# Two modulation panels of the first merge on VectorE, and the first experts' gate products between their gathers

### Which function is being tuned?

```python
ml = split(silu(c) @ w_ada + b_ada, 6)            # 24 panels of 512 columns: the modulation
hl = modulate(rmsnorm(x_lat), ml[0], ml[1])
pl = hl @ w_in                                    # mixers' inputs and the gate logits
# o_att, o_hy, o_lru: three token mixers on pl
g = sigmoid(gate_logits)                          # three gates of width 2048
m = g0 * (o_att @ w_a) + g1 * (o_hy @ w_h) + g2 * (o_lru @ w_l)
x_lat = x_lat + ml[2] * (m @ w_out)
fl = modulate(rmsnorm(x_lat), ml[3], ml[4])
# 16 experts in 4 groups, 2 of one group for each token
for e in range(16):
    act = silu(fl @ w_gate[e]) * (fl @ w_up[e])
    y = y + combine[:, e:e + 1] * (act @ w_down[e])
x_lat = x_lat + ml[5] * y
```

### What does the change do?

The two modulation panels of the first merge are made by `mac_add_up` on VectorE, from slots 4 to 7 of the ring. As VectorE can't count `ring_out` for them, TensorE does it in `ring_read`, with four small products after all sixteen multiply-adds of the panel. The branch chunks now lie in slots 0 to 3, so the high-part buffers and the waits for them change. The eight first gathers are issued two at a time, ahead of each quarter of the first gate products; the read of the number of rounds comes two groups later.

```diff
-        FIRST_BRANCH = {12: (2, 0, 11), 13: (2, 1, 12), 14: (2, 6, 17), 15: (2, 7, 18)}
+        FIRST_BRANCH = {12: (2, 0, 11), 13: (2, 1, 12), 14: (2, 2, 12), 15: (2, 3, 17)}
...
-            for q in range(2):
+            for q in range(4):
                 load(T_MERGE + 2, q, w_br[q])
             for q in range(4):
-                load(T_MERGE + 2, 2 + q, w_ada[4 * A_MERGE + 4 + q])
-            for q in range(2, 4):
-                load(T_MERGE + 2, 4 + q, w_br[q])
+                load(T_MERGE + 2, 4 + q, w_ada[4 * A_MERGE + 4 + q])
...
+            def ring_read(a):
+                pe.wait_ge(mac_used, 16 * (a - A_DVE + 1))
+                pe.wait_ge(ada_copied, START + A_DVE)
+                for _ in range(4):
+                    mm(PS[:, 6, 0:1], ones, ones[:, 0:1]).then_inc(ring_out, 1)
...
-                ada_panel(A_MERGE, T_MERGE + 1, 4)
+                ring_read(A_MERGE)
                 pe.wait_ge(gate_sig, 3)
                 pe.wait_ge(operand_lo, 2)
                 for j, (q0, tiles) in enumerate(BRANCHES):
-                    rows(2 * j, q0 if j == 0 else 4 + q0, q0, inputs_hi[j], inputs_lo[j], tiles,
-                         weave=lambda q: ada_turn(A_MERGE) if j == 0 and q == 0 else None)
-                    if j == 0:
-                        ada_panel(A_MERGE + 1, T_MERGE + 2, 2)
-                    if j == 1:
-                        ada_turn(A_MERGE + 1)
+                    rows(2 * j, q0, q0, inputs_hi[j], inputs_lo[j], tiles,
+                         weave=lambda q: mac_columns(A_MERGE) if j == 0 and q == 0 else None)
+                ring_read(A_MERGE + 1)
+                mac_columns(A_MERGE + 1)
...
-            for v in range(8):
-                if v % 2 == 0:
-                    pe.wait_ge(tok_split, v + 2)
-                gather(0, v if v >= 2 else None, v)
-            pe.wait_ge(acc_done, START + 8)
-            pe.wait_ge(route_ready, 1)
-            nr = pe.value_load(rounds_i[0:1, 0:1], min_val=1, max_val=MAX_ROUNDS)
+            def first_gathers(q):
+                for v in (2 * q, 2 * q + 1):
+                    if v % 2 == 0:
+                        pe.wait_ge(tok_split, v + 2)
+                    gather(0, v if v >= 2 else None, v)
 
             def group(it, now, first=False):
-                pe.wait_ge(acc_done, START + it * 24)
+                if first:
+                    first_gathers(0)
+                else:
+                    pe.wait_ge(acc_done, START + it * 24)
...
                         for q in range(4):
+                            if first and p == 0 and part == 0:
+                                if q < 3:
+                                    first_gathers(q + 1)
+                                pe.wait_ge(acc_done, START + 2 * q + 2)
...
             split(T_MERGE, FIRST_BRANCH[12])
             split(T_MERGE, FIRST_BRANCH[13])
-            ada_copy(A_MERGE, T_MERGE + 1, 8)
             split(T_MERGE, FIRST_BRANCH[14])
             split(T_MERGE, FIRST_BRANCH[15])
-            ada_copy(A_MERGE + 1, T_MERGE + 2, 6)
-            for i in range(2):
-                split(T_LATER, split_waits(i))
+            for i, free in ((0, -4), (1, -6)):
+                split(T_LATER, (0, i, free))
...
+            def mac_add_up(a, q, chunk):
+                used_up = a * 16 + (4 * q - 16 * A_DVE)
+                if q == 0:
+                    dve.wait_ge(mac_row, a + (START - A_DVE))
+                for k in range(4):
+                    s, acc = silu_c[:, 4 * q + k, 0:1], mac[:, k % 2]
+                    if q == 0 and k < 2:
+                        ins = dve.tensor_scalar(acc, chunk[:, k], s, None, ALU.mult)
+                    else:
+                        dve.wait_ge(mac_used, used_up + (k - 1))
+                        ins = dve.scalar_tensor_tensor(out=acc, in0=chunk[:, k], scalar=s, in1=acc, op0=ALU.mult, op1=ALU.add)
+                    ins.then_inc(mac_used, 1)
+                if q == 3:
+                    dve.wait_ge(mac_used, used_up + 4)
+                    dve.wait_ge(ada_turned, a + START)
+                    dve.tensor_tensor(arow[:, :], mac[:, 0], mac[:, 1], ALU.add).then_inc(mac_row, 1)
+
+            def mac_ring_chunk(a, q, turn):
+                dve.wait_ge(ring_in[4 + q], (turn + 1) * 16)
+                mac_add_up(a, q, ring[:, 4 + q])
...
+            mac_ring_chunk(A_MERGE, 0, T_MERGE + 1)
             early_low(42)
+            mac_ring_chunk(A_MERGE, 1, T_MERGE + 1)
             early_low(43)
+            mac_ring_chunk(A_MERGE, 2, T_MERGE + 1)
             split_operand(1, mix_lo, proj[:, 0:12, :], mix_hi)
             split_operand(2, hv_lo, hv, hv_hi)
+            mac_ring_chunk(A_MERGE, 3, T_MERGE + 1)
             split(0, 0)
             split(1, 1)
-            split(2, 6)
-            ada_add(A_MERGE)
-            split(3, 7)
+            split(2, 2)
+            mac_add(A_MERGE)
+            mac_ring_chunk(A_MERGE + 1, 0, T_MERGE + 2)
+            split(3, 3)
             merge(0, 0, T_MERGE + 2, 2)
+            mac_ring_chunk(A_MERGE + 1, 1, T_MERGE + 2)
+            mac_ring_chunk(A_MERGE + 1, 2, T_MERGE + 2)
             split(4, 0)
-            ada_add(A_MERGE + 1)
-            merge(0, 1, T_MERGE + 2, 7)
+            merge(0, 1, T_MERGE + 2, 3)
+            mac_ring_chunk(A_MERGE + 1, 3, T_MERGE + 2)
             split(5, 1)
-            merge(0, 2, T_MERGE + 2, 8)
+            merge(0, 2, T_MERGE + 2, 4)
+            mac_add(A_MERGE + 1)
```

More of the change, by code:

```diff
@@ L317, in build @@
         A_MAC = A_MERGE + 2
+        A_DVE = A_MERGE
         def moe_slot(position):
@@ L380, in load_mac @@
                         if a >= 2:
-                            sp.wait_ge(mac_used, 4 * (a - 1))
+                            sp.wait_ge(mac_used, 4 * (4 * (A_MAC - A_DVE) + a - 1))
                         sp.dma_start(mac_ring[a % 2].rearrange("p a n -> p (a n)"), w_ada[4 * A_MAC + a]).then_inc((mac_in0, mac_in1)[a % 2], 16)
@@ L398, in _ @@
                 if c >= 2:
-                    sp.wait_ge(mac_used, 4 * (20 + c + 1))
+                    sp.wait_ge(mac_used, 4 * (4 * (A_MAC - A_DVE) + 20 + c + 1))
                 load_expert(c, w_exp[c])
@@ L463, in ada_turn, with mac_columns @@
                 last.then_inc(ada_turned, 1)
-            def mac_columns(a, count):
-                pe.wait_ge(mac_row, START + count)
+            def ring_read(a):
[3 more added lines that the diff above has]
+                    mm(PS[:, 6, 0:1], ones, ones[:, 0:1]).then_inc(ring_out, 1)
+            def mac_columns(a):
+                pe.wait_ge(mac_row, a + (START - A_DVE + 1))
                 pe.wait_ge(ada_added, START + a)
@@ L791, in weave_rows @@
                     if j == 2 and q == 1:
-                        mac_columns(n * 2 + A_MERGE, n * 2 - 1)
+                        mac_columns(n * 2 + A_MERGE)
                 for j in range(3):
@@ L801, in merge_part @@
                     rows(2 * j, 4 + q0, first + (12 + q0), inputs_hi[j], inputs_lo[j], tiles)
-                mac_columns(n * 2 + (A_MERGE + 1), n * 2)
+                mac_columns(n * 2 + (A_MERGE + 1))
             pe.wait_ge(nar_first, START + 6)
@@ L973, in _ @@
             group(1, 1)
+            pe.wait_ge(route_ready, 1)
+            nr = pe.value_load(rounds_i[0:1, 0:1], min_val=1, max_val=MAX_ROUNDS)
             with pe.Fori(1, nr * 2) as h:
@@ L1411, in shifted_low, with mac_add @@
                                              in1=both_hi[kt // 8][:, kt % 8, s], op0=ALU.add, op1=ALU.subtract).then_inc(both_low, 1)
+            def mac_add_up(a, q, chunk):
[17 more added lines that the diff above has]
+                mac_add_up(a, q, ring[:, 4 + q])
+            def mac_add(a):
+                dve.wait_ge(ada_turned, START + a + 1)
+                lo, hi = PARAM_AT["b_ada"]
+                bias = par[:, lo:hi].rearrange("p (k b) -> p k b", b=2)
+                dve.tensor_tensor(mod[:, bass.ds(a * 4, 4), 0:1], PS[:, 7, 0:4].unsqueeze(2),
+                                  bias[:, bass.ds(a * 4, 4), 0:1], ALU.add).then_inc(ada_added, 1)
             def streams(q):
@@ L1659, in mac_chunk @@
             def mac_chunk(n, t):
-                count = n * 8 + (t - 8)
                 dve.wait_ge((mac_in0, mac_in1)[t % 2], n * 64 + (16 * (t // 2 + 1) - 64))
[L1663 to L1683, removed]
+                mac_add_up(n * 2 + (A_MERGE + t // 4), t % 4, mac_ring[t % 2])
             def split_operand(count, low, x, high):
```

### Where does the old version spend its time?

One profiled execution on the slowest core, in us unless ns is written; L12 is line 12 of the kernel. 1 busy time (PEld: TensorE's weight loads), 2 busy tenths in 40 slices (PEclk: granted clock), 3 DMA queues, 4 the chain that ended last, 5 costly groups with the idle time before them and its releaser, 6 DMA issues.

```text
span 1435.0 us, 18705 instructions
## 1 busy us (share of the span) xinstructions
PE 1352.1 (94%) x7408; PEld 920.2 (64%) x7408; DVE 739.5 (52%) x1215; ACT 419.6 (29%) x448; POOL 0.2 (0%) x4
## 2 busy tenths in 40 slices
PE   5798999999999999999999999979999999998896
PEld 1255777788887777888888899953443443443443
DVE  4554348865666647667676776461341331322224
ACT  2343248744433233424434333211001000000004
POOL 0000000000000000000000000000000000000000
PEclk9799999999999999999999999979999999999999
DMA  9988656655554368777867785609999999999994
GB/s 366 416 313 348 261 224 238 236 219 220 206 211 174 118 248 361 285 278 263 312 249 285 266 346 183 234 26 423 419 422 419 420 422 421 421 420 422 421 421 166
DMA packets 59561, 434.08 MB, mean 303 GB/s; under 512 B 6624, under 2 KB 6688, under 8 KB 7456
## 3 DMA queue, kind: packets, MB, share of 16 engines
q1 hardware_dynamic: 58176, 421.55, 74.6%
q10 hardware_dynamic: 1312, 11.50, 2.0%
HBM read 430.93 MB, written 2.10 MB: 302 GB/s over the span
## 4 chain that ended last, share of the span: by engine, by line
PE 78%; DMA 8%; DVE 8%; ACT 4%; issue 2%; ACTq 0%; SPq 0%; DVEq 0%
PE ps L439 76%; DMA ring<-w_exp 5%; DMA norm_x<-ctx_t 2%; DMA ring<-w_ada 1%; DVE ring_r L1403 1%; ACT arena_r L1217 1%; ACT arena L1140 1%; DVE kvx L1915 1%; PE ps L689 0%; PE ps L462 0%; DVE arena L1505 0%; DVE spec L1869 0%; DVE arena L1502 0%; DVE spec L1699 0%; DVE kvx L1696 0%
## 5 line engine op out<-in xcount | busy, mean ns | idle before, releaser
L439 PE MATMUL ps<-norm_x_r,ring_r 128*128 128x256 f32 x640 | 185.8, 290 | 1.0 <-ACT proj L1197 1.0
L1657 DVE TENSOR_TENSOR ring_r<-ring,arena_r 128x2048 fp32r<-128x2048 f32 x52 | 118.9, 2289 | 99.7 <-ACT arena_r L1217 85.9
L439 PE MATMUL ps<-arena_r,proj_r 128*128 128x256 f32 (+1 forms) x720 | 153.5, 316 | 5.2 <-DVE kvx L1915 5.2
L439 PE MATMUL ps<-ring_r,norm_x_r 128*128 128x512 f32 x384 | 152.0, 396 | 1.0 <-DVE proj L1555 1.0
L439 PEld LDWEIGHTS ps<-arena_r,proj_r 128*128 128x128 f32 x720 | 113.5, 192 | 33.3 <-issue 19.5
L439 PE MATMUL ps<-arena_r,norm_x_r 128*128 128x512 f32 x432 | 133.2, 389 | 0.0
L439 PEld LDWEIGHTS ps<-norm_x_r,ring_r 128*128 128x128 f32 x640 | 123.3, 193 | 4.1 <-issue 2.0
L1217 ACT ACTIVATE arena_r<-ring 128x2048 fp32r<-128x2048 f32 x42 | 80.3, 1915 | 128.9 <-PE ps L439 120.2
L439 PE MATMUL ps<-ring,norm_x 128*64 128x512 f32 x352 | 100.8, 597 | 5.7 <-DMA ring<-w_exp 4.5
L439 PEld LDWEIGHTS ps<-arena_r,norm_x_r 128*128 128x128 f32 x432 | 81.1, 188 | 16.8
L439 PE MATMUL ps<-ring,spec 128*64 128x512 f32 x328 | 89.9, 596 | 1.6 <-DMA norm_x<-w_exp 1.2
(11 more groups left out here) (317 smaller groups left out, 2379.5 us busy)
## 6 DMA issues: line engine op xcount, KB each, us to landing
ring<-w_exp SPq DMA_DIRECT2D x125, 1024.0 KB, 17.6
ring<-w_in SPq DMA_DIRECT2D x80, 1024.0 KB, 5.0
ring<-w_ada SPq DMA_DIRECT2D x72, 1024.0 KB, 9.6
norm_x<-w_exp SPq DMA_DIRECT2D x34, 1024.0 KB, 16.4
ring<-w_br SPq DMA_DIRECT2D x16, 1024.0 KB, 4.9
ring<-w_out SPq DMA_DIRECT2D x16, 1024.0 KB, 4.9
con<-w_exp SPq DMA_DIRECT2D x16, 1024.0 KB, 17.6
lru_m<-w_exp SPq DMA_DIRECT2D x16, 1024.0 KB, 18.3
```

Of the source, the lines that this page charges most:

```text
L439: return pe.matmul(o, l, r, start=start, stop=stop, **kw)
L1657: dve.tensor_tensor(ring_r[:, slot], ring[:, slot], w_hi[HIGH_OF[slot]], ALU.subtract).then_inc(split_lo, 1)
```

### How long did it take before?

| what | before |
|---|---|
| median of 3 runs | 1434.47 us |
| the profiled execution: its time, its span | 1436.8 us, 1435.0 us |
| TensorE busy, weight loads, VectorE, ScalarE | 94%, 64%, 52%, 29% |
| share of the chain that ended last: TensorE, DMA, VectorE, ScalarE | 78%, 8%, 8%, 4% |
| 500 to 575 us: products of `ring` with `silu_c` (two panels) | 64 records, 7.3 us busy |
| weight loads of `arow` in the later merges' column products | 48 in six panels, median 192 ns |
| VectorE's addition of a panel's two sums to `arow` | 0.69 us |
| DMA share, 950 to 960, 960 to 970, 970 to 980 us | 0.00, 0.41, 1.01 |
| DMA share and rate, 1000 to 1400 us | 1.01, 421 GB/s |
| granted clock, 940 to 950, 950 to 960, 960 to 970 us | 0.50, 1.00, 0.83 |
| the span in 40 slices, TensorE | `5798999999999999999999999979999999998896` |
| the span in 40 slices, VectorE | `4554348865666647667676776461341331322224` |

### Faster or slower?

Change in run time: +0.68%.

The changed kernel takes 1442.70 us (median of 7 runs, 1440.93 to 1446.42), the kernel before 1434.48 us over 7 runs: ratio 1.0068, 95% interval 1.0054 to 1.0082. It is slower by some 8 to 10 us. The time lies above the range that was given.

What follows compares the result with a forecast made beforehand. The prediction took TensorE's order to set the pace in the first merge and the DMA at the experts. It summed 7.5 us lost and 9 us gained to 1433.0 us, range 1428.0 to 1438.5.

Steps and rivals of the forecast that it cites:

- 7.5 us lost in the merge: First merge: 6 us lost as the transposes start at 568 instead of 561.85 us, plus 1 to 2 for the clock.
- 9 us gained at the experts: Experts: first slots free about 9.8 us sooner, gathers between quarters give perhaps 1 us back; the DMA carries 9 on.
- removing the first panel from TensorE gains nothing, as it hid behind the first branch chunk's split: First merge: this panel hides behind the first branch chunk's split, ending at 528.0 us, so removing it gains nothing.
- the second panel's slots would be released only after a series of ScalarE's split, VectorE's split, a merge and four multiply-adds: First merge, after the branches end near 550.4 us: 1.9, 2.3, 2.5 and 2.7 us in series, to 559.8 us.
- this order loses 6 us apart from the clock: First merge: transposes of the next part start at 568 us, where they started at 561.85 us; 6 us lost.
- the branches with the columns: First merge: four branch chunks of about 5.2 us from 528.2 us and column products of 1.6 us, ending near 550.4 us.
- the work from the last multiply-add to the transposes: First merge: from 559.8 us, `ring_read` and columns of 1.6 us each, one gate chunk, then transposes at 568 us.
- the clock costs "1 to 2 more": First merge: 1 to 2 us more lost if nine idle microseconds leave the clock at its lower level for a while.
- the second panel's 3.7 us leave TensorE's path: First merge: the second modulation panel costs about 3.7 us of the path, half of 7.3 us, and goes.
- the experts' slots come free some 10 us sooner: Experts: gate products start by 951.7 instead of 959.61 us, first sixteen take 3.5 instead of 5.35; slots free 9.8 us sooner.
- the DMA carries 9 us of that to the end: Experts: the DMA sets the pace, share 1.01 from 970 us, so 9 us gained is carried to the end.
- the strongest way to the slower side: TensorE, ahead by only the gathers' 6 us, sets the experts' end, while both merge idle stretches halve the clock: 1438 us.

Runs made afterwards that it cites:

- The merge's half alone: The whole change with gathers and experts put back as in the kernel before; 1447.14 us, ratio 1.0103 to the kernel before.
- the experts' half alone: The kernel before, merge untouched, with only the change's first gathers issued between quarters of the gate products; 1429.59 us, ratio 0.9975.
- all seven kernels: Kernel before, whole change, each half alone, and whole change with last multiply-adds early (1436.65 us), TensorE kept busy (1439.87 us), or both (1431.74 us).

### Why the prediction missed

The forecast was 1433.0 us, no change: 7.5 us lost in the merge against 9 us gained at the experts. Measured were about 8 us slower (1442.7 us). The merge's half alone took 1447.1 us, 1.03% more than the kernel before (14.8 us), and the experts' half alone 1429.6 us, 0.25% less (3.6 us). Both terms were wrong in the same direction.

**The main cause of the slower time** is the first merge: from the last gate product to the transposes of the next part the trace shows 50.7 us instead of 39.0 us. Two things make up these 11.7 us: the order of the work costs 6.3 us of them, net of the work that the change takes off TensorE, and the lower clock 5.4 us, as the kernel with TensorE kept busy in its waits had a stretch of 45.3 us. From the last gate product to the end of the trace the kernel is 10.0 us longer: 11.7 us in this stretch, 2.3 us in the output projection and router, less 3.8 us at the experts and 0.2 us elsewhere.

- *The order on VectorE.* The second of two modulation panels of the first merge, made on VectorE since the change, takes sixteen multiply-adds. Its slots of the weight ring are counted free only after the sixteenth, which the program puts behind the split of the next part's first chunk and a merge; that split waits for the last branch product, as the buffer for its high part (ScalarE writes the high part of a chunk, VectorE the low part) is in use until then. TensorE stands idle for 9.6 us. With only the last four multiply-adds moved ahead of that split, the idle time was 2.7 us, the stretch 43.8 us and the time 1436.7 us, 0.40% less than the whole change.
- *The clock.* In each of the two idle stretches, of 3.9 and 9.6 us, TensorE's granted clock falls to its lower level, 1.2 GHz, and stays there for the first work behind it: 0.66 of full speed on average from 520 to 530 us, 0.55 from 550 to 560 us, 0.77 from 560 to 570 us. With unread products in the waits it stayed at 1.00 and the stretch was 45.3 us, 5.4 us less, with the multiply-adds and splits as late as without them. The timed runs fell by only 0.17% (2.4 us), with overlapping intervals, so the size of 5.4 us rests on the trace.

With both repaired, the multiply-adds early and the waits filled, the stretch was 39.75 us and the time 1431.7 us, 0.76% (10.9 us) less than the whole change.

Point by point:

- *That removing the first panel from TensorE gains nothing, as it hid behind the first branch chunk's split: right.* But that panel also kept TensorE busy. Without it 3.9 us are idle, the clock falls, and the 104 records of the branches take 24.95 us; with the wait filled, 23.0 us.
- *That the second panel's slots would be released only after a series of ScalarE's split, VectorE's split, a merge and four multiply-adds: right.* The series was put at 9.4 us from the end of the branches to the last multiply-add, and took 9.5 us (547.8 to 557.3 us).
- *That this order loses 6 us apart from the clock: right in size.* With TensorE kept busy in the waits the stretch is 45.3 us against 39.0 us, 6.3 us. Two terms inside it were mis-sized and nearly cancel, which is luck: the branches with the columns were put at 22.2 us (5.2 us a chunk, where the trace before has 5.51 us for 24 records) and took 23.0 us at the higher clock, and the work from the last multiply-add to the transposes was put at 8.2 us and took 7.5 us.
- *That the clock costs "1 to 2 more": this is the step that failed first.* It was reckoned for the second wait alone in the likeliest case. The two waits together cost 5.4 us, 2.0 us behind the first and 3.4 us behind the second. The Trainium skill's "TensorE: Matmul & The Clock Gate", in its part on the clock gate, says that "the default state is throttled, and activity releases the throttle"; the trace agrees, with 3.65 us for sixteen records of gate products at the higher level and 5.35 us where they followed a pause.
- *That the second panel's 3.7 us leave TensorE's path: true, and worth nothing.* With both repairs the transposes still came 39.75 us after the gates, against 39.0 us, since VectorE's last merge sets them in both kernels. TensorE is 3.9 us sooner through the branches, but VectorE then has two splits and two merges to do (11.5 us) where it had one of each (6.8 us), as the first of these splits waits for a high-part buffer that the last branch chunk now holds.
- *That the experts' slots come free some 10 us sooner: right.* Set against the last token transposes, the DMA stream starts about 11 us after them, where it was 21 us.
- *That the DMA carries 9 us of that to the end: this is the second step that failed.* With the experts' half of the change alone, TensorE itself is only 5.4 us ahead at the second pair of experts, since it does the same gathers, only later. The stream catches up with TensorE's releases, two chunks at a time with two gathers between, and then stands still for moments, in the whole change 235, 251 and 213 GB/s in single slices of 1.5 us where the kernel before had 410 to 431. SyncE, which issues the chunks, waits for TensorE alone there: it issues the first five chunks over 11.4 us, where it took 6.9 us before. With the experts' half alone the stream moves 350 instead of 329 GB/s in the first 100 us behind the last token transposes, so 5 us of its 10 us are left. The trace of the experts' half alone gains the same 5.4 us to the end, the timed runs 3.6 us (1.3 to 5.7).
- *That the strongest way to the slower side is a lead of TensorE's 6 us at the experts, with both idle stretches at the lower clock, 1438 us: both came, but the time is 4.7 us above it.* The lead of TensorE at the second pair of experts was 5.6 us in the whole change, and the DMA, whose share is 1.01 afterwards, carried no more than that. With 6 us gained, 1438 us leave some 9.5 us for the merge, which lost 11.7 us; at the end of the span 3.8 us of the lead were left; and 2.3 us more in the output projection and router are in no term of it.

Not settled: the kernels with the new merge (both panels on VectorE) take 1.6 to 3.3 us longer at the experts. TensorE waits there for expert chunks, from 250 to 300 us behind the last token transposes, 2.8 to 4.5 us instead of 1.5 to 1.8 us, and why these come later is open. So in the whole change a lead of 5.6 us at the second pair of experts is 3.8 us at the end. The output projection with the router behind it is up to 2.8 us longer in some traces; all of it comes from the router's small products, told below, and nothing here shows whether the change has a part in it.

### What carries over to other kernels?

When a tensor's buffer is handed to an in-order engine, look up what stands ahead of its last use there, and what that waits for in turn. A release put behind work that needs the releasing engine's own result makes a chain through all of them. A wait on TensorE can cost more than its length, as the clock may be at its lower level after it (here 2.0 and 3.4 us), so work that seems free in a wait may be what keeps the clock up. When work is taken off an engine, count what the other engines still have to do before the next step: here VectorE's splits and merges ate the 3.9 us. And a refill stream that starts earlier waits for the engine that frees its slots: here 10 us of an earlier start became 5.

### What did the runs show of the hardware?

- Two idle stretches of TensorE, of 3.9 and 9.6 us, cost 2.0 and 3.4 us more in the work that followed. In the kernel before, pauses of 1.8 and 1.4 us at the same places left the granted clock at 1.00; with a pause of 2.7 us, in the kernel with the multiply-adds early, it is 0.50 from 557 to 560 us.
- Right behind the output projection TensorE does the router's products, 48 records of 128x16 in which the weight loads are busy all the time. The granted clock falls to 0.50 while they run or just behind them, though TensorE shows no idle time there (0.76 from 925 to 927 us before the change, 0.71 from 929 to 931 us after it, each then 0.50). They take 5.4 us in the traces of the two kernels with the old merge and 5.7 to 8.1 us in the five with the new one, 7.6 us with the whole change. The Trainium skill's "TensorE: Matmul & The Clock Gate", in the same part on the clock gate, says that the transition out of the lower level varies from run to run; what varies in these traces is the fall.
- The instructions up to the end of the gate products are the same in all seven kernels but for VectorE's first multiply-adds, and the traces reach that end between 517.6 and 522.9 us. One profile against another is no good for differences under 5 us unless both are counted from a common landmark.
